# Expert gate/up products with the token columns as weights and split matrices streamed, and a mixing stage whose convolution runs on VectorE alone

**Profiler page.** How to read it: one execution, slowest core, us unless ns; L and a number is a source line. 1 busy time by engine, 2 the same in 40 slices (tenths; PEclk the granted TensorE clock), 3 DMA queues, 4 the chain that set the end, 5 groups by cost and what they waited for, 6 DMA issues and landing times.

```text
span 1991.3 us, 32606 instructions
## 1 busy us (share of the span) xinstructions
PE 1888.6 (95%) x12553; PEld 1655.0 (83%) x12553; DVE 1091.2 (55%) x1669; ACT 692.0 (35%) x856; POOL 320.8 (16%) x244
## 2 busy tenths in 40 slices
PE   6996867998999999999999999999999999999987
PEld 5884656886868899989998999989998999899956
DVE  3799998467534444444445353545354444444475
ACT  4242432144233342334323332334233432343235
POOL 1067560032000011001211110011110111101000
PEclk9998988999999999999999999999999999999979
DMA  5321222222365989898888989888889888899561
GB/s 176 116 73 53 69 68 74 64 74 74 115 254 193 332 335 330 307 330 344 319 325 315 334 332 320 317 335 333 313 309 344 324 329 306 330 333 323 199 273 42
DMA packets 106177, 484.78 MB, mean 243 GB/s; under 512 B 11208, under 2 KB 12192, under 8 KB 72832
## 3 DMA queue, kind: packets, MB, share of 16 engines
q1 hardware_dynamic: 97712, 463.84, 63.9%
q0 software_dynamic: 8368, 20.50, 3.1%
q10 hardware_dynamic: 64, 0.02, 0.0%
HBM read 476.31 MB, written 16.78 MB: 248 GB/s over the span
## 4 chain that ended last, share of the span: by engine, by line
PE 85%; DVE 12%; ACT 1%; issue 1%; DMA 1%; SPq 0%; POOL 0%; DVEq 0%; ACTq 0%
PE bank L674 46%; PE bank L701 18%; PE bank L488 14%; DVE cv L1196 7%; DVE wlo L1160 2%; PE bank L773 2%; PE bank L663 1%; PE bank L644 1%; PE bank L748 1%; DMA rows<-in_w_dw 1%; PE bank L502 0%; PE bank L561 0%; DVE cv L1313 0%; ACT whi L813 0%; DVE cv L1192 0%
## 5 line engine op out<-in xcount | busy, mean ns | idle before, releaser
L674 PEld LDWEIGHTS bank<-x_T,wslot 128*128 128x128 f32 x8192 | 919.7, 192 | 4.6 <-issue 1.1
L674 PE MATMUL bank<-x_T,wslot 128*128 128x96 f32 x8192 | 919.2, 275 | 0.9 <-DVE x_T L1385 0.9
L1393 DVE TENSOR_TENSOR dn_lo<-wslot,dn_hi 128x2048 fp32r<-128x2048 f32 x128 | 284.8, 2286 | 271.6 <-ACT dn_hi L955 271.6
L1409 DVE TENSOR_TENSOR z<-bank,bexp 128x192 f32<-128x192 f32 x256 | 79.1, 351 | 339.6 <-PE bank L674 334.8
L959 ACT ACTIVATE sg<-z 128x192 f32<-128x192 f32 x128 | 46.5, 363 | 567.7 <-DVE z L1413 567.7
L955 ACT CAST dn_hi<-wslot 128x2048 fp32r<-128x2048 f32 x128 | 235.0, 1896 | 5.4 <-DMA wslot<-in_w_down 4.7
L1196 DVE SCALAR_TENSOR_TENSOR cv<-cin,wdw,cv 128x512 f32<-128x512 f32 x180 | 177.7, 1050 | 0.0
L1119 POOL DMA_INDIRECT y_rows<-yr,idx_s x32 | 30.3, 948 | 910.1 <-ACT yr L968 910.1
L701 PE MATMUL bank<-dn_hi,act_hi 128*96 128x512 f32 x512 | 161.6, 396 | 0.0
L701 PE MATMUL bank<-dn_hi,act_lo 128*96 128x512 f32 x512 | 159.8, 393 | 0.0
L701 PE MATMUL bank<-dn_lo,act_hi 128*96 128x512 f32 x512 | 159.7, 393 | 0.0
(11 more groups left out here) (228 smaller groups left out, 2051.1 us busy)
## 6 DMA issues: line engine op xcount, KB each, us to landing
wslot<-in_w_gu SPq DMA_DIRECT2D x256, 1024.0 KB, 6.5
wslot<-in_w_down SPq DMA_DIRECT2D x128, 1024.0 KB, 6.8
raw<-in_w_in SPq DMA_DIRECT2D x56, 512.0 KB, 3.8
yb<-y_rows SPq DMA_DIRECT2D x4, 2048.0 KB, 11.1
raw<-in_w_ret_out SPq DMA_DIRECT2D x8, 512.0 KB, 3.8
raw<-in_w_conv_out SPq DMA_DIRECT2D x8, 512.0 KB, 3.8
raw<-in_w_o SPq DMA_DIRECT2D x8, 512.0 KB, 3.8
pg_raw<-in_w_ple_gate SPq DMA_DIRECT2D x4, 1024.0 KB, 8.1
```

The lines of the kernel that those rows point to most:

```text
L674: mm = nc.tensor.matmul(bank[b][:, i * CAP:(i + 1) * CAP], wslot[s][:, mt * P:(mt + 1) * P], x_T[:, s, :], start=(s == 0 and i == 0), stop ...
L1393: V.tensor_tensor(dn_lo[r][:], wslot[GU_SLOTS + r][:], dn_hi[r][:].bitcast(F32), ALU.subtract).then_inc(dn_lo_ready, 1)
L1409: ins = V.tensor_tensor(zb[:, half], bank[i][:, half * 2 * CAP:(half + 1) * 2 * CAP] .rearrange("p (i c) -> p i c", c=CAP), bb.unsqueeze(2 ...
```

**Starting point.**

| | before |
|---|---|
| time, median of 3 | 1994.2 us (1994.13 to 1994.35) |
| span of the profiled execution | 1991.3 us |
| PE busy | 1888.6 us (95%) |
| DVE busy | 1091.2 us (55%) |
| ACT busy | 692.0 us (35%) |
| POOL busy | 320.8 us (16%) |
| HBM read | 476.31 MB |

**Reference program.**

```python
h = rms_norm(x, g_mix)
q, k, v, g_ret, glu_a, glu_b, m_ret, m_conv = split(h @ w_in)
ret = head_group_norm(retention_chunkwise(rotary(q), rotary(k) * 128 ** -0.5, v), ret_gn_w)
y_ret = (silu(g_ret) * ret) @ w_ret_out
c = glu_a * sigmoid(glu_b)
c = causal_depthwise_conv(c, w_dw, b_dw)          # 31 taps
c = silu(layer_norm(c, conv_ln_w, conv_ln_b))
y_conv = c @ w_conv_out + b_conv_out
x = x + (sigmoid(m_ret) * y_ret + sigmoid(m_conv) * y_conv) @ w_o
# moe: each token goes to its top 4 of 32 experts
def expert(xe, e):
    gate, up = split(xe @ w_gu[e] + b_gu[e])
    gate = minimum(gate, 7.0); up = clip(up, -7.0, 7.0)
    return ((up + 1.0) * gate * sigmoid(1.702 * gate)) @ w_down[e] + b_down[e]
x = x + moe(rms_norm(x, g_ffn))
x = x + sigmoid(rms_norm(x, g_ple) @ w_ple_gate) * (p @ w_ple_proj)
return rms_norm(x, g_final)
```

**Modification.** In the expert stage, gate/up is made like down: the 96 token columns (`xT_hi`, `xT_lo`) are stationary, and the weights, split into fp32r `hi` and `lo` by ScalarE and VectorE, stream in 512 columns, three products, 96 matmuls an expert. Four `hi` buffers serve all 12 granules of an expert; `lo` overwrites the loaded slot. The bias of gate/up is added by four matmuls with a selecting matrix (`sel`, made by GpSimd) against `b_gu`. The result has tokens on its partitions, so the activation works on 96 x 1024 tiles and is turned by 8 transposes, then split. Down of expert n-1 runs behind gate/up of expert n.

In the mixing stage, each of the first four chunks holds 256 gate and 256 value columns, so that one channel pair of the convolution is ready after each chunk. All 248 tap operations, the rotation of `k`, the sum over channels and the scaling by the inverse deviation move to VectorE, and GpSimd computes nothing there; the affine step of the layer norm moves to ScalarE. `wlo` now overwrites `raw`, so a granule is reloaded when TensorE has used it.

```diff
-DVE_PAIRS, POOL_PAIR = (0, 1, 2), 3
-CONV_STEPS = {3: 6, 4: 5, 5: 6, 6: 4, 7: 6, 8: 5, 9: 5, 10: 5, 11: 3}
-CONV_START = 6
-TAP_STEPS = {5: (3,) * 4, 6: (3,) * 4, 8: (3,) * 4, 9: (4,) * 4, 10: (4, 4)}
+CONV_STEPS = {(1, 3): 4, (2, 0): 6, (2, 1): 6, (2, 2): 6, (2, 3): 4, (3, 0): 6, (3, 1): 6, (3, 2): 6, (3, 3): 4,
+              (4, 0): 6, (4, 1): 6, (4, 2): 6, (4, 3): 4, (5, 0): 6, (5, 1): 6, (5, 2): 6, (5, 3): 6,
+              (6, 0): 3, (6, 1): 3, (6, 2): 3, (6, 3): 3, (7, 0): 3, (7, 1): 3, (7, 2): 3, (7, 3): 3,
+              (8, 0): 6, (8, 1): 6, (8, 2): 5, (8, 3): 6, (9, 0): 6, (9, 1): 6, (9, 2): 6, (9, 3): 2,
+              (10, 0): 8, (10, 1): 8, (10, 2): 8, (10, 3): 2, (11, 0): 8, (11, 1): 1, (11, 2): 6, (11, 3): 8,
+              (12, 0): 1, (12, 1): 6, (12, 2): 8, (12, 3): 1, (13, 0): 8, (13, 1): 8, (13, 2): 6}
...
-        wlo = [at(f"wlo{s}", M + 32 + 4 * s, [P, 2, NCOL], F32R) for s in range(4)]
+        wlo = [at(f"wlo{s}", M + 4 * s, [P, 2, NCOL], F32R) for s in range(4)]
...
+        lo = [at(f"lo{s}", M + kb, [P, 2 * D], F32R) for s, kb in
+              enumerate([48, 56, 64, 72, 80, 88, 97, 105, 145, 153, 165, 173])]
+        hi = [at(f"hi{i}", M + kb, [P, 2 * D], F32R) for i, kb in enumerate([32, 40, 0, 8])]
...
             def chunk(src, c, column):
                 for s in range(4):
-                    if not isinstance(c, int) or c > 0:
-                        sp.wait_ge(lo_ready, 4 * (c - 1) + s + 1)
+                    if s < 3:
+                        sp.wait_ge(gran_used, 3 * (c - 1) + s + 1)
+                    else:
+                        sp.wait_ge(bank_done, 4 * c)
                     sp.dma_start(raw[s][:], src[s, :, :, bass.ds(column, NCOL)]).then_inc(raw_in[s], 16)
+            def glu_chunk(c):
+                half = NCOL // 2
+                for s in range(4):
+                    if c and s < 3:
+                        sp.wait_ge(gran_used, 3 * (c - 1) + s + 1)
+                    elif c:
+                        sp.wait_ge(bank_done, 4 * c)
+                    sp.dma_start(raw[s][:, :, 0:half],
+                                 win_g[s, :, :, COL_GLU_B + c * half:COL_GLU_B + (c + 1) * half]).then_inc(raw_in[s], 16)
+                    sp.dma_start(raw[s][:, :, half:NCOL],
+                                 win_g[s, :, :, COL_GLU_A + c * half:COL_GLU_A + (c + 1) * half]).then_inc(glu_in[s], 16)
...
+            def load_gate_up(n, e):
+                for s in range(GU_SLOTS):
+                    sp.wait_ge(gu_used, GU_SLOTS * (n - 1) + s + 1)
                     load_slot(e, s)
+            def load_down(n, e):
+                for r in range(4):
+                    sp.wait_ge(dn_used, 4 * (n - 1) + r + 1)
+                    load_slot(e, GU_SLOTS + r)
...
+            sp.wait_ge(bgu_ready, 1)
+            load_slot(0, GU_SLOTS + 3)
+            load_gate_up(1, 1)
+            with sp.Fori(1, NE - 1) as e:
+                load_gate_up(e + 1, e + 1)
+                load_down(e, e)
+            load_down(NE - 1, NE - 1)
...
+            def gate_up(n, c):
+                pe.wait_ge(sel_ready, n + 1)
+                pe.wait_ge(xT_lo_ready, c + 1)
                 for b in range(4):
-                    mm = gate_up(GU_SLOTS - 2, b)
-                    if b == 3:
-                        mm.then_inc(slot_used, 1)
-                    gate_up(GU_SLOTS - 1, b).then_inc(gu_done, 1)
-                turn_x(c + 1)
-                pe.wait_ge(yr_ready, 2 * n + 2)
+                    nc.tensor.matmul(bank[b][0:CAP, :], sel[:], b_gu[:, b * NCOL:(b + 1) * NCOL],
+                                     start=True, stop=False)
+                for s in range(GU_SLOTS):
+                    pe.wait_ge(gu_lo, GU_SLOTS * n + s + 1)
+                    terms = ((xT_hi, hi[s % 4]), (xT_hi, lo[s]), (xT_lo, hi[s % 4]))
+                    if s < GU_SLOTS - 1:
+                        for a, w in terms:
+                            for b in range(4):
+                                mm = nc.tensor.matmul(bank[b][0:CAP, :], a[:, s, :], w[:, b * NCOL:(b + 1) * NCOL],
+                                                      start=False, stop=False)
+                    else:
+                        for b in range(4):
+                            for i, (a, w) in enumerate(terms):
+                                mm = nc.tensor.matmul(bank[b][0:CAP, :], a[:, s, :], w[:, b * NCOL:(b + 1) * NCOL],
+                                                      start=False, stop=(i == 2))
+                            if b == 1:
+                                mm.then_inc(gate_done, 1)
+                    mm.then_inc(gu_used, 1)
+            def down(n):
+                pe.wait_ge(yr_ready, n + 1)
                 for r in range(4):
-                    pe.wait_ge(dn_lo_ready, 4 * n + r + 1)
-                    pe.wait_ge(act_lo_ready, 4 * n + r + 1)
+                    pe.wait_ge(dn_lo, 4 * n + r + 1)
                     for kk in range(2):
                         kt = 2 * r + kk
-                        for i, (a, w) in enumerate(((act_hi, dn_hi[r]), (act_hi, dn_lo[r]), (act_lo, dn_hi[r]))):
+                        for i, (a, w) in enumerate(((actT_hi, hi[r]), (actT_hi, lo[GU_SLOTS + r]), (actT_lo, hi[r]))):
                             for n2 in range(2):
                                 mm = nc.tensor.matmul(bank[4 + n2][0:CAP, :], a[:, kt, :],
                                                       w[:, kk * D + n2 * NCOL:kk * D + (n2 + 1) * NCOL],
                                                       start=(kt == 0 and i == 0), stop=(kt == CT - 1 and i == 2))
-                                if kt == CT - 1 and i == 2:
-                                    mm.then_inc(y_done, 1)
-                    if r < 3:
-                        mm.then_inc(slot_used, 1)
+                    mm.then_inc(dn_used, 1)
+            def one_pass(n0, c0):
+                gate_up(n0, c0)
+                turn_x(c0 + 1, None)
+                turn_act(n0, c0)
+                with pe.Fori(1, NE) as e:
+                    gate_up(n0 + e, c0 + e)
+                    turn_x(c0 + e + 1, n0 + e)
+                    pe.wait_ge(actT_lo_ready, n0 + e)
+                    down(n0 + e - 1)
+                    turn_act(n0 + e, c0 + e)
+                pe.wait_ge(actT_lo_ready, n0 + NE)
+                down(n0 + NE - 1)
...
+            def gate_up_hi(n, slots, first=False, second=False):
+                for s in slots:
+                    act.wait_ge(w_in_s[s], 16 * (n + 1))
+                    if s >= 4:
+                        act.wait_ge(gu_used, GU_SLOTS * n + s - 3)
+                    elif second:
+                        act.wait_ge(gu_used, GU_SLOTS * n + s - 3)
+                    elif not first:
+                        act.wait_ge(dn_used, 4 * (n - 2) + s + 1)
+                    nc.scalar.copy(hi[s % 4][:], wslot[s][:]).then_inc(gu_hi, 1)
+            def down_hi(n, r, last=False):
+                act.wait_ge(w_in_s[GU_SLOTS + r], 16 * (n + 1))
+                if last:
+                    act.wait_ge(dn_used, 4 * (n - 1) + r + 1)
+                else:
+                    act.wait_ge(gu_used, GU_SLOTS * (n + 1) + r + 5)
+                nc.scalar.copy(hi[r][:], wslot[GU_SLOTS + r][:]).then_inc(dn_hi, 1)
+            def sigmoid(n):
+                act.wait_ge(z_ready, n + 1)
+                nc.scalar.activation(banks[0:CAP, 0:2, :].rearrange("p b n -> p (b n)"), zg[0:CAP, :], ACT.Sigmoid,
+                                     scale=ALPHA).then_inc(sg_ready, 1)
+            def x_T_hi(c):
+                act.wait_ge(xt_done, c + 1)
+                nc.scalar.copy(xT_hi[:].rearrange("p (j k) c -> p j (k c)", j=2),
+                               banks[:, 6:8, 0:4 * CAP]).then_inc(xT_hi_ready, 1)
+            def act_T_hi(n):
+                act.wait_ge(at_done, n + 1)
+                nc.scalar.copy(actT_hi[:].rearrange("p (j k) c -> p j (k c)", j=2),
+                               banks[:, 6:8, 0:4 * CAP]).then_inc(actT_hi_ready, 1)
+            def take_y(n, last=False):
+                act.wait_ge(dn_used, 4 * n + 4)
+                act.wait_ge(rows_left, n + 1)
+                act.wait_ge(act_ready, n + (1 if last else 2))
+                nc.scalar.copy(yr[0:CAP, :], banks[0:CAP, 4:6, :].rearrange("p b n -> p (b n)")).then_inc(yr_ready, 1)
+            def one_pass(n0, c0, first):
+                if first:
+                    gate_up_hi(n0, range(2), first=True)
+                x_T_hi(c0)
+                if first:
+                    gate_up_hi(n0, range(2, 4), first=True)
+                else:
+                    for s in range(4):
+                        act.wait_ge(w_in_s[s], 16 * (n0 + 1))
+                        act.wait_ge(dn_used, 4 * (n0 - 1) + s + 1)
+                        nc.scalar.copy(hi[s][:], wslot[s][:]).then_inc(gu_hi, 1)
+                gate_up_hi(n0, range(4, GU_SLOTS))
+                sigmoid(n0)
+                x_T_hi(c0 + 1)
```

(198 more changed lines are left out.)

297 lines of the change are left out of this document (98 added, 199 removed).

**Outcome.** Change in run time: -7.6%.

| | before | after |
|---|---|---|
| time, median | 1994.3 us (4 runs) | 1843.9 us (1842.5 to 1845.0, 4 runs) |
| ratio | | 0.924 (95% interval 0.923 to 0.926) |
| span of the profiled execution | 1991.3 us | 1843.2 us |
| PE busy | 1888.6 us (95%) | 1743.5 us (95%) |
| DVE busy | 1091.2 us (55%) | 1526.2 us (83%) |

The account below looks back on a forecast made before the run. TensorE was taken to bound both changed stages, with VectorE the limit in one stretch. From 1994 us, 128 off for experts, 50 off for mixing and 8 added for filling and draining gave 1824 us, range 1785 to 1885.

Parts of the forecast that it names:

- A steady expert after the change: Expert stage: 36.6 us an expert, 4.0 us less than before, for 32 experts 128 us.
- The count of TensorE's work: Expert stage after the change: gate/up 22.9 us, down 11.0 and two turnings 1.7, 35.6 us of TensorE an expert.
- crowded queues: Expert stage: nearly full queues and handoffs through four buffers cost something, so 36.6 us is taken over TensorE's 35.6.
- The starting point: Expert stage before the change: TensorE never rests and needs about 40.6 us an expert.
- DMA's floor: Expert stage: DMA must bring 12.6 MB an expert at 368 GB/s at most, which takes 34.2 us.
- Filling, draining and the stages around the experts: Expert stage: filling and draining the longer expert pipeline costs 8 us.
- Mixing stage: From 100 to 350 us TensorE loses 65 us; 50 of them were expected back.
- GpSimd's work slows VectorE: Mixing stage: taps take 746 ns at the median, up to 1870 while GpSimd works; with it silent, 248 cost about 185 us.
- The step that failed: Mixing stage: each chunk has about as much VectorE work as TensorE work (22 us).
- The sum: Whole kernel: 1994 - 128 - 50 + 8 = 1824 us.

**Why the prediction was right, and where its terms were off.**

The direction, the main mechanism and the range (1785 to 1885 us) held: the kernel went from 1994 to 1844 us, where 1824 us had been forecast. That the number came within 20 us is partly luck, as three terms missed by 23 to 26 us each, and the one in the kernel's favour took off one of the two against it. The main cause of the outcome is TensorE's time for gate/up in the expert stage, where TensorE was never idle before the change. A granule of weights with 96 tokens was 16 float32 matmuls, which the profile shows as 32 instructions of 0.112 us each (3.6 us); it is now 12 fp32r matmuls of 512 columns at 0.231 us (2.8 us). Gate/up goes from 28.5 to 23.1 us, the turning of the activation adds 0.6 us, an expert goes from 40.3 to 35.5 us, and the stage of 32 experts from 1290 to 1156 us. With 26 of the 128 gate/up matmuls left out of the kernel before (5.8 us, about what the change saves there), that kernel took 1814.7 us, 180 us less; with 12 left out (2.7 us) 1909.5 us, 85 us less for the 86 us taken away. TensorE's time in this stage is the kernel's time, in the old order of the experts, down to the 34 to 35 us an expert at which DMA is full.

- **A steady expert after the change: forecast 36.6 us, measured 35.5.** The count of TensorE's work gave 35.6 us, and 1 us had been added for crowded queues. It was not needed: TensorE was busy 1000 of 1000 us. The starting point was also 0.3 us too long (40.6 us, measured 40.3), so an expert saved 4.8 us where 4.0 had been forecast. VectorE came as estimated, 33.3 us an expert for 33, ScalarE 26.2 us for 28. But the next limit is near. With one of down's three products left out (3.7 us an expert) the changed kernel fell by only 28.5 us, to 1815.4 us, 0.9 us an expert. DMA's floor, forecast at 34.2 us, showed as 34.0 us when 52 of the 128 gate/up matmuls were left out of the kernel before. That the two agree is luck: the 12.6 MB of the forecast counts the weights alone, where 369 GB/s for 35.5 us make 13.1 MB an expert, and 368 GB/s was not the most that DMA gave, as it ran there at 383 to 390.
- **Filling, draining and the stages around the experts: forecast 8 us, measured 34.** The forecast named only filling and draining and put the other stages at nothing. The expert stage holds 20 us more than 32 steady experts: the first expert has nothing to run behind its activation (a wait of 4.1 us), the last down waits 8.2 us for the last activation's split, and TensorE is busy 7.6 us longer than 32 steady experts need, with granted clocks of 0.90 and 0.93 in the stretches around its waits. Routing took 8.7 us longer, 5.1 of them the wait for the split tokens, which ScalarE casts only after two granules of weights (591.5 to 595.1 us), and the tail 4.9 us longer, 3.2 of them between the last down and TensorE's next work; why is not shown.
- **Mixing stage: forecast 50 us back, measured 27.** That GpSimd's work slows VectorE was right: without it each tap takes 747 ns, where they had averaged 1050, and 60 additions on GpSimd that nobody needs, put into the changed kernel, made the 43 taps beside them 1750 ns long and cost it 39 us. The step that failed was to compare only the amounts of work of VectorE and TensorE in a chunk. VectorE works in order, and `wlo` now overwrites `raw`: the third of a chunk's four granules of weights is loaded only after TensorE has used the same one of the chunk before, is cast and subtracted, and then 6 to 8 taps stand ahead of the emptying of the banks. Ahead of the longest wait its cast began at 267.1 us, TensorE started the last matmul of its chunk at 268.1 us, and the emptying began only at 276.5 us. TensorE waited 3.3 to 8.8 us in five chunks for it. With the banks emptied ahead of those taps, and nothing else changed, the kernel took 1814.2 us, 29.7 us less, and of these waits only 1.3 and 3.5 us were left. Over the stage TensorE was idle 19.8 us less, and busy 9.3 us less for the same matmuls, with the granted clock at 0.99 instead of 0.97. What separate buffers for `wlo` would give was not run.
- **The sum.** The steady experts saved 154 us (32 x 4.8) where 128 had been forecast, 26 us more. The rest took it back and more: mixing gave 27 us and not 50, and filling, draining, routing and tail cost 34 us and not 8. Together that is 147 us, beside the 148 us between the two spans.

On the port: the Trainium skill, "SBUF — State Buffer", section "SBUF: two separate sides", calls what VectorE and GpSimd share "an exclusive lock", which a VectorE operation with two SBUF inputs and a GpSimd operation that reads SBUF take in turn, each for its whole length. The traces agree. A tap reads two tiles in SBUF: with additions put on GpSimd (1648 ns each on average), the 43 taps beside them took 1743 to 1780 ns, where a tap takes 747 without them. The emptying of a bank reads one tile in PSUM and one in SBUF, and stayed at 673 to 678 ns beside the same additions.

**What to carry to other kernels.**

For each loop body count TensorE's instructions of each form at their measured pace, and compare the orientations: here 12 fp32r matmuls of 512 columns beat 16 float32 ones of 96 (2.8 us against 3.6 for a granule of weights), though the hi/lo split loads VectorE and ScalarE. Then write down the floors of DMA and VectorE beside it, since a gain on TensorE is one to one only down to the next floor (here 34 to 35 us an expert).
Where an engine works in order, what matters is not how much it has to do in a chunk but what stands ahead of the operation that another engine waits for; and a buffer reused in place makes its reload, and what stands behind it, wait for the last use.
Pipelining one iteration behind the next costs its filling and draining once (here 20 us): look at the first and the last iteration too, not only at the steady one.

**What the hardware showed that was not expected.**

A float32 matmul counts as two instructions in the profile: the kernel before has 128 gate/up matmuls an expert, 4096 in all, and not the 256 that its description gives, and the profile shows 8192. A cut planned by the profile's count was therefore twice as large as meant. And one core's DMA ran at 383 to 390 GB/s at a share of 0.99, where the steady part of the kernel before (320 GB/s at 0.87) had been taken to mean 368 at most: the share and the rate do not scale into each other exactly.
